# Neighbourhood attention: scores from four 64x64 products on the quarters of the array, in place of two products with a zero-padded operand

**Trace summary.** One profiled execution on the slowest core, in us unless ns is written; L12 is line 12 of the kernel. 1 busy time (PEld: TensorE's weight loads), 2 busy tenths in 40 slices (PEclk: granted clock), 3 DMA queues, 4 the chain that ended last, 5 costly groups with the idle time before them and its releaser, 6 DMA issues. The chain is left out here.

```text
span 3784.4 us, 39798 instructions
## 1 busy us (share of the span) xinstructions
PE 3437.5 (91%) x15608; PEld 2584.0 (68%) x15608; DVE 1755.3 (46%) x3011; ACT 986.1 (26%) x1674; POOL 142.1 (4%) x208
## 2 busy tenths in 40 slices
PE   7998798987999999999998988897787999999997
PEld 4485444444787778888886776674465778888886
DVE  5446625445333255444446644354755344333335
ACT  2325622212422131111113332442111231111112
POOL 3100000000100000000000010110000000000000
PEclk8999999996999999999998989998888999999999
DMA  5430000000333132212222132233324011111111
GB/s 213 162 123 12 9 23 23 15 9 6 137 109 109 72 108 79 88 67 89 78 78 97 45 81 74 76 114 109 95 78 145 34 67 45 52 48 44 55 44 45
DMA packets 75772, 279.52 MB, mean 74 GB/s; under 512 B 10583, under 2 KB 30039, under 8 KB 58104
## 3 DMA queue, kind: packets, MB, share of 16 engines
q1 hardware_dynamic: 37048, 166.63, 12.9%
q0 software_dynamic: 21936, 102.66, 7.4%
q10 hardware_dynamic: 16656, 8.42, 1.3%
HBM read 246.11 MB, written 31.59 MB: 73 GB/s over the span
## 5 line engine op out<-in xcount | busy, mean ns | idle before, releaser
L2060 PE MATMUL banks<-input_parts,weight_parts 128*128 128x512 f32 x1344 | 522.8, 389 | 0.0
L2061 PE MATMUL banks<-input_parts,weight_parts 128*128 128x512 f32 x1344 | 522.8, 389 | 0.0
L2062 PE MATMUL banks<-input_parts,weight_parts 128*128 128x512 f32 x1344 | 522.8, 389 | 0.0
L2134 DVE TENSOR_TENSOR before_split<-before_split,banks 128x512 f32<-128x512 f32 x88 | 60.5, 688 | 557.0 <-PE banks L2062 557.0
L2143 DVE SCALAR_TENSOR_TENSOR x<-banks,parameters,x 128x512 f32<-128x512 f32 x352 | 254.7, 748 | 113.8 <-PE banks L2062 113.3
L2060 PEld LDWEIGHTS banks<-input_parts,weight_parts 128*128 128x128 f32 x1344 | 252.3, 188 | 52.4
L2062 PEld LDWEIGHTS banks<-input_parts,weight_parts 128*128 128x128 f32 x1344 | 252.3, 188 | 52.4
L2061 PEld LDWEIGHTS banks<-input_parts,weight_parts 128*128 128x128 f32 x1344 | 252.3, 188 | 52.4
L2060 PE MATMUL banks<-hidden_parts,weight_parts 128*128 128x512 f32 x704 | 273.9, 389 | 0.0
L2061 PE MATMUL banks<-hidden_parts,weight_parts 128*128 128x512 f32 x704 | 273.9, 389 | 0.0
L2062 PE MATMUL banks<-hidden_parts,weight_parts 128*128 128x512 f32 x704 | 273.9, 389 | 0.0
(11 more groups left out here) (541 smaller groups left out, 5719.8 us busy)
## 6 DMA issues: line engine op xcount, KB each, us to landing
weight_ring<-in_w_gu SPq DMA_DIRECT2D x44, 1024.0 KB, 4.9
weight_ring<-in_mod_w POOLq DMA_DIRECT2D x24, 1024.0 KB, 5.3
weight_ring<-in_w_down SPq DMA_DIRECT2D x22, 1024.0 KB, 4.8
weight_ring<-in_w_merge SPq DMA_DIRECT2D x24, 512.0 KB, 3.6
weight_ring<-in_dft SPq DMA_DIRECT2D x12, 1024.0 KB, 5.2
x<-in_x_t POOLq DMA_DIRECT2D x2, 4096.0 KB, 18.3
weight_ring<-in_w_ada_rest POOLq DMA_DIRECT2D x8, 1024.0 KB, 5.3
weight_ring<-in_w_hgrn SPq DMA_DIRECT2D x8, 1024.0 KB, 4.9
```

The lines of the kernel that those rows point to most:

```text
L2060: e.matmul(bank, w_hi, hi, start=(k == 0), stop=False)
L2061: e.matmul(bank, w_hi, lo, start=False, stop=False)
L2062: mm = e.matmul(bank, w_lo, hi, start=False, stop=(k == len(terms) - 1))
L2134: e.tensor_tensor(a, a, pg.ps[:, (ff + 1 - f0) % NB, :], ALU.mult).then_inc(pg.ps_free, 2)
```

**Timings so far.**

| | before |
|---|---|
| time, median of 3 runs | 3788.05 us (3775.64 to 3789.51) |
| profiled execution, time | 3786.06 us |
| profiled execution, span | 3784.4 us |
| mean granted TensorE clock | 0.944 |
| TensorE matmul busy | 3437.5 us (91%) |
| TensorE weight load busy | 2584.0 us (68%) |
| VectorE busy | 1755.3 us (46%) |
| ScalarE busy | 986.1 us (26%) |
| GpSimd busy | 142.1 us (4%) |
| score products (one line, 64 matmul records) | 590 to 1193 ns each, from 2392.7 to 2481.6 us |
| the two memsets of the padded operand (GpSimd) | 1.83 and 1.81 us, from 2368.4 to 2372.1 us |
| TensorE busy from 2410 to 2470 us | 60.00 of 60 us, granted clock 1.00 |
| TensorE busy from 2382 to 2392.7 us | 0.06 of 10.7 us; DMA engines busy 1.00 |

**Reference program.**

```python
def neighborhood_attention(u, rpb):
    b, L, _ = u.shape
    rows = L // GRID_W                       # 16
    kh = min(NA_KH, rows)                    # 8
    q, k, v = [t.reshape(b, rows, GRID_W, NA_HEADS, NA_HEAD_DIM).transpose(0, 3, 1, 2, 4)
               for t in jnp.split(u, 3, axis=-1)]
    r = jnp.arange(rows)
    row_idx = jnp.clip(r - kh // 2, 0, rows - kh)[:, None] + jnp.arange(kh)[None, :]
    dr_idx = row_idx - r[:, None] + (NA_KH - 1)
    scale = NA_HEAD_DIM ** -0.5

    def col_block(j0):
...
        bias = rpb[:, dr_idx[:, None, :, None], dc_idx[None, :, None, :]]
        s = jnp.einsum('bhrqd,bhrkud->bhrqku', qb, kb).astype(F32) * scale + bias.astype(F32)
        s = jnp.where(valid[:, None, :], s, -jnp.inf)
        p = jax.nn.softmax(s.reshape(s.shape[:4] + (kh * NA_KSPAN,)), axis=-1)
        p = p.reshape(s.shape).astype(u.dtype)
        return jnp.einsum('bhrqku,bhrkud->bhrqd', p, vb)
```

**Modification.** The queries are loaded as they are stored, in two tiles of 128 channels, into `qf`, without zeros. The scores of one grid row are taken at once: four products of 64 channels by 64 queries by 512 keys, one for each head, on the four quarters of the array (which half of the rows is set by the operands' partitions `64w`, which half of the columns by the output's partitions `64n`). Output bank `w` then holds head `w` of tile 0 in its lower half and head `w` of tile 1 in its upper half, where before a bank held the two heads of one tile. So the layouts of the value weights, the bias table, the gain of the norm after the attention and the rows of the output projection are permuted on the host: the heads' order 0, 1, 2, 3 becomes 0, 2, 1, 3. The score products of a grid row wait for the maxima of both iterations of the row before.

```diff
-    QD = m(2, 16, P)
+    qf = m(2, T)
+    more = m(2 * T)
...
-    tables, moved = pg.shared_sem("operands_cleared", 1), pg.shared_sem("operands_loaded", 16 * 9)
+    moved = pg.shared_sem("operands_loaded", 16 * 6)
 
     def pool(e):
         e.wait_ge(pg.stage_done, 3 * k_at)
-        e.memset(QD[0:64, :, :, 64:128], 0.0)
-        e.memset(QD[64:128, :, :, 0:64], 0.0).then_inc(tables.sem, 1)
         e.dma_start(table, pg.d["na_bias"]).then_inc(moved.sem, 16)
         proj.landed(e, "nqk")
-        for t in range(2):
-            for hh in range(2):
-                r = slice(64 * hh, 64 * hh + 64)
-                e.dma_start(QD[r, t, :, r], proj.nqk[t, r].rearrange("p (a b) -> p a b", b=64)).then_inc(moved.sem, 16)
+        e.dma_start(qf, proj.nqk[0:2].rearrange("t p n -> p t n")).then_inc(moved.sem, 16)
         e.dma_start(kf, proj.nqk[2:4].rearrange("t p n -> p t n")).then_inc(moved.sem, 16)
         e.dma_start(v, proj.nv.rearrange("c p n -> p c n")).then_inc(moved.sem, 16)
...
     def tensor(e):
         yield 20
-        tables.wait(e, 1)
-        moved.wait(e, 16 * 9)
-
-        def scores(i):
-            r, pair, base = where(i)
-            if i >= 2:
-                sm.wait(e, i - 1)
-            e.matmul(pg.ps[:, i % 2, :], QD[:, pair, r, :], kf[:, pair, base * 64:base * 64 + HALF],
-                     start=True, stop=True).then_inc(sc.sem, 1)
+        moved.wait(e, 16 * 6)
+
+        def scores(row):
+            _, _, base = where(2 * row)
+            if row:
+                sm.wait(e, 2 * row)
+            for n in range(2):
+                for w in range(2):
+                    rows = slice(64 * w, 64 * w + 64)
+                    mm = e.matmul(pg.ps[64 * n:64 * n + 64, w, :], qf[rows, n, row * 64:row * 64 + 64],
+                                  kf[rows, n, base * 64:base * 64 + HALF], start=True, stop=True)
+                    if n == 1:
+                        mm.then_inc(sc.sem, 1)
...
-                mm = e.matmul(pg.ps[:, 4 + i % 2, 0:P], vv[:, pair * P:(pair + 1) * P], PT[:, i % 2, b, :],
+                mm = e.matmul(pg.ps[:, 4 + i % 2, 0:P], vv[:, w * P:(w + 1) * P], PT[:, i % 2, b, :],
                               start=(b == 0), stop=(b == 3))
             mm.then_inc(pv.sem, 1)
 
         for i in range(N + 3):
-            if i < N:
-                scores(i)
+            if i < N and i % 2 == 0:
+                scores(i // 2)
             if 2 <= i < N + 2:
                 turn(i - 2)
             if i >= 3:
...
-    o["w_zv"] = pairs(w[:, 0:256], na[:, 512:768])
+    heads = lambda v: v.reshape(2, 2, 64, -1).transpose(1, 0, 2, 3).reshape(256, -1)
+    o["w_zv"] = pairs(w[:, 0:256], heads(na[:, 512:768].T).T)
...
-    o["w_out2"] = fm_groups(l0["w_out_2"], 2)
+    out2 = l0["w_out_2"]
+    o["w_out2"] = fm_groups(np.concatenate([out2[0:256], heads(out2[256:512]), out2[512:]]), 2)
...
-    o["na_bias"] = bias.transpose(0, 2, 1, 3).reshape(2, P, 15 * 64).transpose(1, 0, 2)
+    bias = bias.reshape(2, 2, 15, 64, 64).transpose(1, 0, 3, 2, 4)
+    o["na_bias"] = bias.reshape(2, P, 15 * 64).transpose(1, 0, 2)
...
-    put("na_g", column(l0["na_norm_g_2"]))
+    put("na_g", column(l0["na_norm_g_2"].reshape(2, 2, 64).transpose(1, 0, 2)))
```

More of the change, by code:

```diff
@@ L2884, in values @@
         def values(i):
-            r, pair, base = where(i)
+            r, w, base = where(i)
             pt.wait(e, i + 1)
```

**Predicted.** TensorE was taken to set the pace of the attention loop. Loop 13 us less 3 for ScalarE's copy leaves 10, plus 5 at the entry: 3788 - 15 = 3773 us, range 3763 to 3787.

**Outcome.** About level: a run takes 0.19% less time than it did.

| | before | after |
|---|---|---|
| time, median of 20 runs | 3783.29 us (3775.3 to 3793.54) | 3776.38 us (3767.64 to 3786.42) |
| profiled execution, span | 3784.4 us | 3778.3 us |
| mean granted TensorE clock | 0.944 | 0.941 |
| TensorE busy (records) | 3437.5 us | 3434.6 us |
| GpSimd busy | 142.1 us | 135.5 us |

The ratio is 0.9981, 95% interval 0.9972 to 0.999: a gain of 6.9 us, between 4 and 11, well under 0.5%. With more runs the kernel before has a median of 3783.3 us, 4.8 less than the three runs that the prediction started from.

What follows compares the result with a forecast made beforehand.

Steps and rivals of the forecast that it cites:

- The quarters overlap, about 0.9 us per grid row: Attention loop's score products: four 64x64 products overlap, taking about 0.9 us per grid row in place of 1.72; 13 us removed.
- The copy of the transposes is close, take off 0.2 us per row: Attention loop: value matmuls due at 2.45 us, ScalarE's copy they read ends at 2.42; deduct 0.2 us per row, 3 us.
- the loop's 13 us: Attention loop: 0.8 us saved on each of 16 grid rows, before 3 us deducted for ScalarE's copy, leaving 10 us.
- 5 us at the entry: TensorE's 10.6 us entry wait: one contiguous load replaces two memsets and four strided loads, saving 5 us.
- A half-overlap would leave 3783, none 3810: Score products: overlap by halves alone leaves only the entry's gain, 3783 us; no overlap adds 27.5 us, 3810 us; slower 0.07.

**Why the prediction was right in time and too high in its gain.**

**The main cause.** The change gained 6.9 us of 3783 (interval 4 to 11). Its two parts, read from the traces: the first scores to the sums of the norm behind the attention took 97.5 us in place of 100.7, which is 3.2 us; and the entry waited 5.2 us for its operands in place of 10.6. The same loads waited up to 7.7 us in other kernels, and the old ones 10.4 us at the least, which makes the entry's part 2.7 to 5.5 us. The loop gave so little for two reasons. First, four small products are not as cheap as the 0.86 us of one padded product: a set of them costs 1.12 us, and the products around it take 0.17 us more, so TensorE's own work fell by only 0.43 us per grid row, from 5.76 to 5.33. Second, most of these 0.43 us went into a wait for ScalarE: the second value products of a row waited for an output bank that ScalarE emptied last, and a row took 5.73 us, or 5.60 in four of the 13 settled rows. With ScalarE's output copies moved ahead of its exponentials every settled row took 5.33 us, and the stretch 93.5 us.

**The range held, partly by its starting point.** The forecast was 3773 us, with a range of 3763 to 3787, and most likely a change of less than 0.5%; measured were 3776.4 us. But the forecast gain was 15 us and the measured one 6.9. The sum began at 3788 us, the median of three runs; twenty runs put the kernel before at 3783.3. The gain was put 8.1 us too large and the start 4.8 us too high, and that the two errors offset each other was luck.

**"The quarters overlap, about 0.9 us per grid row": the mechanism was right, the price too low, and this is the larger part of the miss.** Half-height products of an earlier stage had been the evidence; a set of them took 0.96 us to a next product that was half-height too, so the return to full products was not in it. The four products took 1.02 us from their start to the transposes, plus 0.10 us more ahead of them than any other product had (0.33 us behind the last projection product where 0.23 is usual): 1.12 us. With all four on one quarter they took 3.57 us and the kernel 3815 us. The surplus of 0.26 us over the 0.86 us of streaming hardly depends on the number of products: two 64x128 products cost 1.16 us, a surplus of 0.30, and four on a single quarter leave 0.23 us. The weight loads show where it sits. In the kernel after, TensorE's loads wait behind "issue" before the set and behind it:

```profile
2405.30 0.21 PEld L2871 LDWEIGHTS banks<-work 64*64 64x64 f32 x8 [0.37 <-issue]
2406.32 0.42 PEld L2881 LDWEIGHTS banks<-parameters,work 128*128 128x128 f32 x4 [0.81 <-issue]
```

The transposes' first load starts at 2406.32, with their first matmul. In the kernel before it started 0.43 us ahead of that matmul, beside the padded product. The Trainium skill, "TensorEngine Tiling (Array Packing)", Key Properties, says that a change of tiling mode, not just of the tile, drains TensorE. The traces agree as far as a price goes: 0.23 to 0.30 us for each set between full products, with halves as with quarters, and no load ahead of time at either border. Whether it is a drain that the hardware does, no run here shows.

**"The copy of the transposes is close, take off 0.2 us per row": the wrong wait, its size near by luck.** The forecast saw that without a score product in every second iteration the values would be due about when ScalarE's copy of the transposed probabilities ends, and deducted 3 us. It followed one of the two waits in `values` and not the other. The copy costs at most 0.03 us per row (with the order moved the values start 0.46 us behind the transposes, which need 0.43). The output bank comes free only behind the exponential (0.84 us), the copy (about 0.5 us) and the two output copies (0.43 us), all in one queue that can't start until VectorE has the maximum: 2.96 us from the end of the scores to the values, where TensorE's own work would have had them at about 2.5. The gap was 0.88 us in place of 0.43. The kernel before has this wait once, behind its last score product, where the second transposes also have none ahead of them; there the values follow after 1.01 us:

```profile
2484.01 0.60 PE L2881 MATMUL banks<-parameters,work 128*128 128x128 f32 x4
2485.02 1.13 PE L2891 MATMUL banks<-work 128*128 128x128 f32 x8 [0.41 <-ACT work L2945]
```

A settled row of 5.73 us divides so: 4.90 us (5.76 less one product of 0.86), 0.26 for the set, 0.40 for ScalarE (5.73 less the 5.33 of the moved order), and 0.17 of small rises at the borders of products. With the order moved these are: the first transposes take 0.49 in place of 0.43 us, the second 0.46, and the values behind them 0.91 in place of 0.82.

So the loop's 13 us became 3.2, not 10. By the forecast's terms a settled row came to 5.16 us (5.76 less 0.8, plus 0.2); on average it took 5.69. Of the 0.53 us between them, 0.37 are the price of the set and the rises around it (5.33 with the order moved, less the 4.96 that 5.76 less 0.8 gives), and 0.16 are the wait for ScalarE beyond the 0.2 deducted. In the 13 settled rows the change alone gains 0.9 us, and with the order moved 5.6. Of the rest of the 3.2 us, 1.4 come from the first rows and 0.9 from the end. The first rows have few transposes and values, but part of their 1.4 us is the clock: from the first scores it was granted at 0.50 for 4.8 us before and 3.2 us after. Half of the difference, 0.8 us, is an estimate of what that gave. Among the other kernels, the one on a single quarter left out, it was 3.5 to 5.3 us, with both kinds of loads, so this share is not shown to be the change's.

**"5 us at the entry": right within the scatter.** Three kernels with the old loads waited 10.4, 10.6 and 10.6 us, four with the new ones 5.2, 6.3, 7.5 and 7.7 us: 3.9 us between the means. That the memsets make most of it was not shown: with them alone put back the wait was 8.3 us, near the upper end of the same loads without them. Nor is a cost of the four strided loads shown: counted from the issue behind the memsets, the first scores came after 20.6 to 21.1 us with them and after 18.2 to 21.3 us without.

**"A half-overlap would leave 3783, none 3810": neither came.** Half an overlap would have left the four products at 1.72 us; they took 1.02. With no overlap, all four on one quarter, the kernel took 3815 us, in the way that the forecast had named, a little dearer since the set's surplus came on top.

**What looked like a loss and was not.** In the profiled execution after the change 3.3 us were lost again 110 us later: after a wait of 13 us for a load the granted clock stayed at 0.50 for about 13 us (1.2 GHz of the two levels 1.2 and 2.4), where before it was back after about 6 us. The distance from that load to a fixed later wait is 18.0 us before and 21.3 us after, but 17.7, 17.4, 17.9, 17.7, 20.9 and 17.2 us in the six other kernels that were run. Four of those, 17.2 to 17.9 us, have the quarter or half products in them. It is scatter from one execution to the next and not an effect of the change.

**What to carry to other kernels.**

Before taking work off the engine that sets the pace, list every semaphore that its next instructions wait for, buffers to be reused included, and follow each back to its place in the other engine's queue; the one that comes last sets the new period. If a freed buffer stands behind work that depends on the very instruction that was shortened, move it ahead of that work: here the late order cost nothing before the change (5.76 us a row either way) and 0.3 to 0.4 us a row after it. Look at the start and the end of a loop for such a wait, where the work that hides it is already missing. Small products on separate parts of TensorE's array do run at once, but count a price for each set between full products: here 0.26 us for the set and 0.17 for the products around it, half of the 0.86 us that was to be gained. Longer or adjacent sets should pay it less often; no run here tried that.

**What the runs showed of the hardware.**

- Four 64x64x512 float32 products on the four quarters took 1.02 us together, and 3.57 us on one quarter: a factor of 3.5. Row parts and column parts were used at once here; both row parts wrote to different banks.
- A set of partial-array products between full-array ones costs 0.23 to 0.30 us beyond its streaming: 0.30 for two halves, 0.26 for four quarters, 0.23 for four products on one quarter.
- The Trainium skill, "TensorEngine Tiling (Array Packing)", PSUM Bottleneck, warns that after a fourfold speedup of TensorE the copies out of PSUM may become the limit. The traces agree, here at a factor of 1.7 (1.72 us to 1.02): in nine of the 13 settled rows TensorE stood idle for 0.28 us until two output copies of 0.43 us together had ended.
- The four loads into the padded queries moved at 180 to 220 GB/s, the contiguous load of the same bytes beside other loads at 320 to 430 GB/s. Here are the rates of 40 slices of 0.75 us (from 2362 to 2392 us), first of the quarter products with the old loads, then of the change. The low rates from the tenth slice on in the first are those four loads. The low rates near the end of both, about 200 to 250 GB/s, belong to the last two loads of values, of 448 KB each. Those are not strided in this way, but they fill 64 partitions each, as the four do. So the low rate may be that of loads to half of the partitions, and no run here tells the two apart.

```profile
GB/s 0 0 0 123 92 358 379 371 320 180 208 180 208 191 180 218 393 404 415 355 350 350 350 240 197 213 229 224 295 339 66 0 0 0 0 0 0 0 0 0
```

```profile
GB/s 0 0 0 60 191 410 295 176 174 420 338 358 326 415 426 377 404 426 421 415 355 350 328 197 197 202 224 240 246 306 202 11 0 0 0 0 0 0 0 0
```

- After the same wait of 12 to 14 us for a load the granted clock stayed at 0.50 for 4 to 6 us in six kernels and for about 13 us in two. The distance to a fixed later wait spread from 17.2 to 21.3 us with it: 4 us, more than half of what this change gains.
